# Six PSUM banks, a later sum of squares and x in pieces at the head of an encoder kernel

## The chip, the cores and the metric

The kernel runs as one program on the 8 cores of one Trainium2 chip. Each core computes one 64-frame chunk of the output (the order of chunks over cores is 0, 7, 2, 5, 1, 6, 3, 4) and recomputes what it needs of the frames before it; nothing passes between cores. The metric is the device time of the slowest core in microseconds.

## The reference

The model takes x (512 frames of 1024 numbers, float32) through two layers. Every layer has a feed-forward part, a mixer and a second feed-forward part, each behind an RMS norm:

```
def rmsnorm(x, g):
    y = xf * lax.rsqrt(jnp.mean(xf * xf, axis=-1, keepdims=True) + EPS)
    return (y * g)
def swiglu(x, w_gu, w_down):
    g, u = jnp.split(x @ w_gu, 2, axis=-1)
    return (jax.nn.silu(g) * u) @ w_down
...
h = h + 0.5 * swiglu(rmsnorm(h, ffn_norm[layer, 0]), ffn_w_gu[layer, 0], ffn_w_down[layer, 0])
```

w_gu is 1024 x 5632, w_down 2816 x 1024. The mixer of layer 0 is a gated linear recurrence (RG-LRU), that of layer 1 a windowed attention with sinks. This case is about the first feed-forward part of layer 0, which every core computes for all 512 positions of its prefix.

## The kernel before

**Layout.** Frames are columns. x is `h[128, 8, 512]`: 8 tiles of 128 features, 512 frames, 2 MB. All weights come as one stream of blocks of 128 x 1024 float32 (512 KB), block b into a place of SBUF chosen ahead of time; the first places are nine of `raw_early`, then three of `raw_more` and nine of `raw_first`.

**First feed-forward.** It has three parts of 6, 8 and 8 hidden tiles (`PARTS`). A part first runs its gate and up blocks, two for each hidden tile (block 0 gate of tile 0, block 1 up of tile 0, block 2 gate of tile 1, and so on), then eight down blocks. One block gives one output tile of 128 x 512 in one PSUM bank: bank b mod `BANKS`, with `BANKS = 4`, for the first 68 blocks.

**Split operands.** Each operand is held as a rounded head (float32r) and a rest. ScalarE writes the head of a weight block into `w_hi` (line 546), VectorE or GpSimd the rest into `w_lo` (line 439): VectorE for blocks 0 to 3, GpSimd from block 4 on. Both buffers are rings of four slots (`RING = 4`), so block 4 takes the slot of block 0. x times its gain is split the same way: `hg_hi` on ScalarE (line 549), `hg_lo` on VectorE (line 888). For each 128 rows of x TensorE then runs three matmuls (lines 1351, 1352, 1353: head by head, head by rest of x, rest by head of x), 24 in a block of 8 tiles.

**The norm.** The gained x goes into the matmuls unscaled. The factor 1/rms of each frame is applied when a bank is drained: ScalarE squares the tiles (line 555), VectorE adds them up (line 884), TensorE sums over partitions with a matrix of ones into bank 7 (line 1365, called behind block 1), ScalarE takes the root (line 559), VectorE the reciprocal (line 894), and from then on VectorE drains banks with a multiplication (line 900).

**Order on the engines.** Programs are written out by hand for each engine. ScalarE at the head: issue the parameters, then x tiles 2, 4, 6 and the tables; round tile 0 of x; round block 0's weights; tiles 1 to 7 of x; block 1's weights; eight squares with blocks 2 and 3's weights behind the fourth and the eighth; `root(0)`. VectorE follows with the rests in the same order, then `invert(0)`. SP issues x tile 0, block 0, x tiles 1, 3, 5, 7, then all other blocks. Behind that head comes the loop over hidden tiles; on ScalarE, with b the gate block of the tile:

```
act.wait_ge(drained, b + 1)
nc.scalar.activation(tmp[:, 1, :], tmp[:, 0, :], ACT.Silu).then_inc(silu_done, 1)
round_weights(b)
round_weights(b + 1)
act.wait_ge(act_product, n + 1)
```

`round_weights(b)` rounds the blocks that take the slot of block b, so b + 4 in this stretch, once block b has been used. VectorE's loop drains bank of b, drains bank of b + 1, multiplies by the Silu, and forms the rest of the product (line 961). TensorE's `ring_group(b)` waits for the drain of block b - 4, which had the same bank, and for the block's rest, and runs the block.

**After it** come the recurrence, whose matmuls use banks 0 to 7, and the later stages over the last 128 or 64 frames, in which the weights stream straight from memory into the matmuls.

Of the kernel before, what the change touches and what calls it, by code (L numbers as in the profile page):

```python
# [9 lines left out]
F32 = mybir.dt.float32  # L10
F32R = mybir.dt.float32r
ALU = mybir.AluOpType
ACT = mybir.ActivationFunctionType
# [7 lines left out]
P = 128  # L21
S = 512
D = 1024
DT = D // P
# [13 lines left out]
BLK = DT * P  # L38
HALF = BLK // 2
RING = 4  # L40
RAW_EARLY = 9
BANKS = 4
PARTS = ((0, 6), (6, 8), (14, 8))
assert sum(n for _, n in PARTS) == FT

# [45 lines left out]

TURN_BEHIND = 4


HALF_B_BEHIND = (0, 1, 0)

# [41 lines left out]
PLACE = raw_places()  # L138
LAST_IN_PLACE = [max((n for n in range(b) if PLACE[n] == PLACE[b]), default=None) for b in range(N_BLOCKS)]
LOADS = [sum(PLACE[n] == PLACE[b] for n in range(b + 1)) for b in range(N_BLOCKS)]  # L140


def chunk_ends(f):
# [48 lines left out]
def trunk_program(nc, x, params, weights, tables, out):  # L192
    with ExitStack() as ctx:
# [13 lines left out]
        def sem(name):  # L207
            return ctx.enter_context(nc.semaphore(name))

        h = sb("h", [P, DT, S])  # L210
# [3 lines left out]
        rstd, sqsum = norms[:, 0, :], norms[:, 1, :]  # L214
        sq = sb("sq", [P, 2, S])
        tmp = sb("tmp", [P, 4, S])
        tab = sb("tab", [P, T_END])
        vec = sb("vec", [P, V_END])
        ones = sb("ones", [P, P])
# [81 lines left out]
        bank = [ctx.enter_context(nc.psum_tensor(f"bank{n}", [P, S], F32)) for n in range(8)]  # L301
# [11 lines left out]
        hgv_hi, hgv_lo, actv_hi, actv_lo = (prefix(t) for t in (hg_hi, hg_lo, act_hi, act_lo))  # L313
# [13 lines left out]
        k_turned = sqsum[:, :].rearrange("p (v a t) -> p v a t", v=KV_HEADS, a=2)  # L327

        raw_loaded = {place: sem("raw_loaded_" + place[0] + str(place[1])) for place in sorted(set(PLACE))}
        x_loaded = [sem(f"x_loaded{t}") for t in range(DT)]  # L330
        params_loaded = sem("params_loaded")
        tables_loaded = sem("tables_loaded")
        consts_set = sem("consts_set")
        lru_const = sem("lru_const")
        lru_const_exp = sem("lru_const_exp")
        w_rounded = sem("w_rounded")
        w_rest_dve = sem("w_rest_dve")
        w_rest_pool = sem("w_rest_pool")
        w_used = sem("w_used")
# [75 lines left out]
        def wait_rest(engine, b):  # L415

            if rest_on_pool(b):
                engine.wait_ge(w_rest_pool, POOL_RESTS[b] + 1)
            else:
                engine.wait_ge(w_rest_dve, DVE_RESTS[b] + 1)  # L420
# [38 lines left out]
        def weight_slot(b):  # L459

            n = W_SLOT[b]
            return w_hi[:, n, :], w_lo[:, n, :]
# [9 lines left out]
        @block.sync  # L472
        def _(sp):
            def load(b):
                place = PLACE[b][0]
                if LAST_IN_PLACE[b] is not None:

                    wait_taken(sp, LAST_IN_PLACE[b])
                elif place == "act":

                    sp.wait_ge(w_used, LRU0)
                elif place == "prefix":

                    sp.wait_ge(hg_split, 2 * DT)
                    sp.wait_ge(band_copied, 1)
                elif place == "hg":

                    sp.wait_ge(w_used, XB[DT - 1] + 1)
                elif place.startswith("slot"):

                    sp.wait_ge(w_used, LAST_IN_SLOT[int(place[-1])] + 1)
                elif place == "last":

                    sp.wait_ge(y_product, len(Y_PIECES))
                for i, piece in enumerate(pieces(b)):
                    sp.dma_start(raw(b)[:, piece], weights[b, :, piece]).then_inc(
                        last_piece_loaded if i else raw_loaded[PLACE[b]], 16)

            sp.dma_start(h[:, 0, :], x[:, 0, :]).then_inc(x_loaded[0], 16)
            load(0)  # L500
            for t in range(1, DT, 2):
                sp.dma_start(h[:, t, :], x[:, t, :]).then_inc(x_loaded[t], 16)
            for b in range(1, N_BLOCKS):
                load(b)

            sp.wait_ge(out_ready, 1)
            sp.dma_start(out[:, OUT_HALVES[0], :], gained[:, 1, OUT_HALVES[0], 0:CHUNK]).then_inc(stored, 16)
# [30 lines left out]
        def _(act):  # L538
            def round_weights(b):

                for n in split_behind(b):
                    if b >= 0:
                        act.wait_ge(w_used, b + 1)
                    cols = slice(0, block_columns(n))
                    act.wait_ge(raw_loaded[PLACE[n]], 16 * LOADS[n])
                    nc.scalar.activation(weight_slot(n)[0][:, cols], raw(n)[:, cols], ACT.Copy).then_inc(w_rounded, 1)  # L546
# [16 lines left out]
            act.dma_start(vec[:, :], params).then_inc(params_loaded, 16)  # L563
            act.wait_ge(consts_set, 1)
            nc.scalar.activation(warm[:, :], ones[:, 0:1], ACT.Copy)
            for t in range(2, DT, 2):
                act.dma_start(h[:, t, :], x[:, t, :]).then_inc(x_loaded[t], 16)
            act.dma_start(tab[:, :], tables).then_inc(tables_loaded, 16)
            act.wait_ge(params_loaded, 16)
            for o in range(DT):  # L570
                act.wait_ge(x_loaded[o], 16)
                gain_head(V_FFN, o)
                if o == 0:
                    round_weights(-RING)
            round_weights(1 - RING)
            for o in range(DT):
                square(0, o)
                if o in (3, 7):
                    round_weights(2 + o // 4 - RING)
# [295 lines left out]
        def _(dve):  # L875
            def split_weights(b):
                for n in split_behind(b):
                    if not rest_on_pool(n):
                        weight_rest(dve, nc.vector, n, w_rest_dve)
# [17 lines left out]
            def drain_scaled(dst, b, g):  # L897

                dve.wait_ge(w_used, b + 1)
                nc.vector.tensor_tensor(dst, bank[g % BANKS][:, :], rstd[:, :], ALU.mult).then_inc(drained, 1)  # L900

            lc_steps = [0]

# [34 lines left out]
            for o in range(DT):  # L938
                gain_rest(0, V_FFN, o)
                if o == 0:  # L940
                    split_weights(-RING)
            split_weights(1 - RING)
            for o in range(DT):
                add_square(0, o)
# [5 lines left out]
            for part, (first, tiles) in enumerate(PARTS):  # L950
                for t in range(tiles):
                    b, n = GU1[part] + 2 * t, first + t
                    drain_scaled(tmp[:, 0, :], b, b)
                    split_weights(b)
                    drain_scaled(tmp[:, 2, :], b + 1, b + 1)
                    dve.wait_ge(silu_done, n + 1)
                    dve.wait_ge(drained, b + 2)
                    nc.vector.tensor_tensor(tmp[:, 3, :], tmp[:, 1, :], tmp[:, 2, :], ALU.mult).then_inc(act_product, 1)
                    split_weights(b + 1)
                    dve.wait_ge(act_rounded, n + 1)  # L960
                    nc.vector.tensor_tensor(actv_lo[:, t, :], tmp[:, 3, :], actv_hi[:, t, :].bitcast(F32),  # L961
                                            ALU.subtract).then_inc(act_split, 1)
                    if n == PARTS[0][1]:
                        lru_constants()
                last = part == len(PARTS) - 1
                if last:
                    nc.vector.memset(sqsum[:, :], 0.0).then_inc(sq_summed, 1)
                for o in range(DT):
                    b = DOWN1[part] + o
                    dve.wait_ge(w_used, b + 1)  # L970
                    nc.vector.scalar_tensor_tensor(h[:, o, :], bank[b % BANKS][:, :], 0.5, h[:, o, :], ALU.mult,  # L971
                                                   ALU.add).then_inc(drained, 1)
                    if last and o:
                        add_square(1, o - 1)
                        gain_rest(1, V_MIX, o - 1)
                    if not last:
                        split_weights(b)
# [361 lines left out]
        def _(pe):  # L1339
# [15 lines left out]

            def ring_group(b, k_tiles, x_hi, x_lo, ready):

                if b >= BANKS:
                    pe.wait_ge(drained, b + 1 - BANKS)
                wait_rest(pe, b)  # L1360
                group(weight_slot(b), bank[b % BANKS], k_tiles, x_hi, x_lo, ready, w_used)

            def sum_prefix_squares(norm):
                pe.wait_ge(sq_summed, 9 * (norm + 1))
# [1 line left out]
                                 ).then_inc(rms_summed, 1)  # L1366


            pe.wait_ge(consts_set, 3)
            for part, (first, tiles) in enumerate(PARTS):  # L1370
                for n in range(2 * tiles):
                    b = GU1[part] + n
                    ring_group(b, DT, hgv_hi, hgv_lo, lambda k: pe.wait_ge(hg_split, k + 1))
                    if b == 1:
                        sum_prefix_squares(0)
                for o in range(DT):
                    b = DOWN1[part] + o
                    ring_group(b, tiles, actv_hi, actv_lo, lambda k: pe.wait_ge(act_split, first + k + 1))
# [390 lines left out]
```

## Time and profile before

| what | value |
|---|---|
| median of 2 runs | 785.88 us (784.82 to 786.95) |
| the profiled execution | 785.96 us |
| its span, slowest core (7) | 783.9 us |
| spans of the 8 cores | 779.6 to 783.9 us |
| TensorE busy | 743.5 us, 95% |
| VectorE, ScalarE, GpSimd busy | 314.4, 259.3, 165.7 us |
| mean DMA rate | 211 GB/s |

The profile is of one execution; every time in its views counts from the first instruction of the core. A timeline row gives start, duration, engine, line, operation and tiles, and in brackets the idle time of the engine before it with what ended it. PE is TensorE, PEld its weight load, DVE is VectorE, ACT ScalarE, POOL GpSimd; SPq and ACTq are their queues of DMA issues. An engine's start-to-start distance is the better measure of matmul time, since matmuls overlap in the pipeline.

### The profile page before, as it was taken

The page shows a single profiled execution, that of the slowest core. Times are in us where ns is not written, and L with a number is a line of the kernel's source. Part 1 is how long each engine was busy: PE and PEld are TensorE (multiplying, and loading weights), DVE is VectorE, ACT ScalarE, POOL GpSimd, SP SyncE. Part 2 cuts the span into 40 slices and gives each one's busy share as a digit, 9 for nine tenths or more (in the row PEclk, how much of TensorE's full clock was granted, in tenths as well). Part 3 has the DMA queues.
Part 4 walks back from the last instruction along what each step waited for, and adds up shares of the span by engine and source line. Part 5 has one row for each costly group of instructions (what it writes and reads, how often), then busy time and mean ns, then how long its engine had stood idle before and what let it go on. Part 6 is the DMA issues. An engine that isn't in the chain of part 4 may idle for free.

```text
span 783.9 us, 8038 instructions; the slowest of 8 cores (779.6 to 783.9 us)
## 1 busy us (share of the span) xinstructions
PE 743.5 (95%) x3170; PEld 502.0 (64%) x3170; DVE 314.4 (40%) x434; ACT 259.3 (33%) x347; POOL 165.7 (21%) x80
## 2 busy tenths in 40 slices
PE   3899999999999999999999999999999999999775
PEld 2688788888888888878866644788443344632211
DVE  3753214533311333433667869987012113221101
ACT  4632223333221332334237685886000001310001
POOL 0074353554443544443100000000000000000000
PEclk9999999999999999999999999999999999999998
DMA  8993333323233220111792498999999999999994
GB/s 240 336 318 96 112 123 108 105 83 106 90 101 107 82 81 27 54 55 54 231 325 88 158 325 281 312 340 323 335 339 323 346 318 338 321 345 321 342 336 133
DMA packets 47604, 165.74 MB, mean 211 GB/s; under 512 B 6224, under 2 KB 6352, under 8 KB 47568
## 3 DMA queue, kind: packets, MB, share of 16 engines
q1 hardware_dynamic: 46320, 163.99, 63.4%
q10 hardware_dynamic: 1248, 1.25, 0.6%
q8 instruction: 25, 0.41, 0.2%
q14 instruction: 11, 0.09, 0.0%
HBM read 164.96 MB, written 0.26 MB: 211 GB/s over the span
## 4 chain that ended last, share of the span: by engine, by line
PE 84%; DMA 9%; DVE 3%; ACT 2%; issue 1%; SPq 1%; DVEq 0%; ACTq 0%
PE bank L1351 16%; PE bank L1353 16%; PE bank L1352 16%; PE bank L1398 8%; PE bank L1423 7%; PE bank L1437 5%; PE bank L1410 5%; DMA raw_early<-weights_dram 4%; PE bank L1467 3%; DMA raw_hg<-weights_dram 3%; PE bank L1441 2%; DMA raw_act<-weights_dram 2%; PE bank L1515 1%; PE bank L1516 1%; PE bank L1482 1%
## 5 line engine op out<-in xcount | busy, mean ns | idle before, releaser
L1351 PE MATMUL bank<-hg_hi,w_hi 128*128 128x512 f32 x416 | 164.8, 396 | 13.6 <-DVE w_lo L439 13.6
L1352 PE MATMUL bank<-hg_lo,w_hi 128*128 128x512 f32 x416 | 162.8, 391 | 0.0
L1353 PE MATMUL bank<-hg_hi,w_lo 128*128 128x512 f32 x416 | 162.7, 391 | 0.0
L1351 PEld LDWEIGHTS bank<-hg_hi,w_hi 128*128 128x128 f32 x416 | 78.6, 189 | 31.2 <-issue 13.3
L439 POOL TENSOR_TENSOR w_lo<-raw_early,w_hi 128x1024 fp32r<-128x1024 f32 x30 | 75.0, 2505 | 110.4 <-ACT w_hi L546 110.4
L1352 PEld LDWEIGHTS bank<-hg_lo,w_hi 128*128 128x128 f32 x416 | 78.7, 189 | 17.3 <-issue 1.0
L1353 PEld LDWEIGHTS bank<-hg_hi,w_lo 128*128 128x128 f32 x416 | 78.6, 189 | 16.4
L439 POOL TENSOR_TENSOR w_lo<-raw_first,w_hi 128x1024 fp32r<-128x1024 f32 (+1 forms) x27 | 62.8, 2327 | 77.6 <-ACT w_hi L546 77.6
L900 DVE TENSOR_TENSOR tmp<-bank,norms 128x512 f32<-128x512 f32 x44 | 30.2, 690 | 118.3 <-PE bank L1353 118.2
L1351 PE MATMUL bank<-act_hi,w_hi 128*128 128x512 f32 x176 | 68.7, 391 | 1.3 <-DVE act_lo L961 1.3
L1353 PE MATMUL bank<-act_hi,w_lo 128*128 128x512 f32 x176 | 68.5, 389 | 0.0
L1352 PE MATMUL bank<-act_lo,w_hi 128*128 128x512 f32 x176 | 68.5, 389 | 0.0
L519 POOL TENSOR_TENSOR rs<-mean_sq,minus_half 128x1 f32<-128x1 f32 x6 | 4.2, 701 | 264.5 <-DVE mean_sq L1182 252.4
L546 ACT ACTIVATE w_hi<-raw_early 128x1024 fp32r<-128x1024 f32 x37 | 38.6, 1052 | 60.3 <-PE bank L1353 55.1
L546 ACT ACTIVATE w_hi<-raw_first 128x1024 fp32r<-128x1024 f32 (+1 forms) x29 | 28.9, 996 | 69.0 <-PE bank L1353 69.0
L971 DVE SCALAR_TENSOR_TENSOR h<-bank,h 128x512 f32<-128x512 f32 x24 | 16.6, 692 | 85.4 <-PE bank L1353 85.4
L961 DVE TENSOR_TENSOR act_lo<-tmp,act_hi 128x512 fp32r<-128x512 f32 x22 | 42.8, 1944 | 17.4 <-ACT act_hi L593 17.4
L589 ACT ACTIVATE tmp<-tmp 128x512 f32<-128x512 f32 x22 | 13.9, 632 | 86.0 <-DVE tmp L900 86.0
L1351 PEld LDWEIGHTS bank<-act_hi,w_hi 128*128 128x128 f32 x176 | 33.0, 188 | 8.9 <-DVE act_lo L961 2.1
L1353 PEld LDWEIGHTS bank<-act_hi,w_lo 128*128 128x128 f32 x176 | 33.0, 188 | 6.9
L1352 PEld LDWEIGHTS bank<-act_lo,w_hi 128*128 128x128 f32 x176 | 33.0, 188 | 6.8
L1437 PE MATMUL bank<-w_hi,rounded_view 128*128 128x512 f32 (+1 forms) x96 | 36.2, 381 | 0.3 <-DVE rounded_view L1116 0.2
(248 smaller groups left out, 970.2 us busy)
## 6 DMA issues: line engine op xcount, KB each, us to landing
raw_early<-weights_dram SPq DMA_DIRECT2D x95, 512.0 KB, 11.1
raw_act<-weights_dram SPq DMA_DIRECT2D x53, 512.0 KB, 9.8
raw_hg<-weights_dram SPq DMA_DIRECT2D x48, 512.0 KB, 15.5
raw_more<-weights_dram SPq DMA_DIRECT2D x30, 512.0 KB, 13.4
raw_ring<-weights_dram SPq DMA_DIRECT2D x26, 512.0 KB, 13.6
h<-weights_dram SPq DMA_DIRECT2D x24, 512.0 KB, 14.5
raw_first<-weights_dram SPq DMA_DIRECT2D x22, 512.0 KB, 3.3
raw_first<-weights_dram SPq DMA_DIRECT2D x8, 384.0 KB, 16.9
```

What stands on the lines that cost most here:

```text
L439: unit.tensor_tensor(lo[:, cols], raw(b)[:, cols], hi[:, cols].bitcast(F32), ALU.subtract).then_inc(done, 1)
L546: nc.scalar.activation(weight_slot(n)[0][:, cols], raw(n)[:, cols], ACT.Copy).then_inc(w_rounded, 1)
L900: nc.vector.tensor_tensor(dst, bank[g % BANKS][:, :], rstd[:, :], ALU.mult).then_inc(drained, 1)
L961: nc.vector.tensor_tensor(actv_lo[:, t, :], tmp[:, 3, :], actv_hi[:, t, :].bitcast(F32), ALU.subtract).then_inc(act_split, 1)
L1351: nc.tensor.matmul(dst, hi, x_hi[:, k, :], start=(k == 0), stop=False)
L1352: nc.tensor.matmul(dst, hi, x_lo[:, k, :], start=False, stop=False)
L1353: mm = nc.tensor.matmul(dst, lo, x_hi[:, k, :], start=False, stop=(k == k_tiles - 1))
L1398: mm = nc.tensor.matmul(dst[n * CHUNK:(n + 1) * CHUNK, 0:cols], x[:, k, :], raw(b)[:, at:at + cols], start=(k == 0), stop=(k == DT - 1))
L1410: mm = nc.tensor.matmul(dst[n * CHUNK:(n + 1) * CHUNK, :], x[:, k0 + n, :], raw(b)[:, n * HALF:(n + 1) * HALF], start=(k0 == 0), stop=(k0 ...
L1423: mm = nc.tensor.matmul(dst[:, 0:cols], x[:, k, :], raw(b)[:, at:at + cols], start=(k == 0), stop=(k == k_tiles - 1))
L1437: nc.tensor.matmul(dst[:, 0:cols], band_x_hi[:, k, :], w[:, at:at + cols], start=(k == 0 and i == 0), stop=False)
L1467: mm = nc.tensor.matmul(gate_bank(hb, n)[:, :], raw(GATE[hb])[:, at:at + P], lru_x[:, (2 * hb + k) % 4, :], start=(k == 0), stop=(k == 1))
```

## The change

`FIRST_BANKS = 6` replaces `BANKS` for the 68 blocks of the first feed-forward, in `ring_group` and in the two drains. `sum_prefix_squares(0)` is called behind block 3 in place of block 1. x comes in five pieces, tiles 0, 1, 2-3, 4-5 and 6-7; the first is issued by SP, the other four by ScalarE, and SP goes from x tile 0 to block 0, in two halves, and on to block 1. The tables are issued by ScalarE behind the rounding of block 1. ScalarE and VectorE split the first half of block 0 behind x tile 0 and the second half behind tile 3, and TensorE waits for the first half at k = 0 and for the second at k = 4. Ahead of all blocks TensorE runs 26 matmuls of 128 x 128 ones into bank 5.

```diff
+FIRST_BANKS = 6
+WARM_MATMULS = 26
+X_PIECES = ((0, 1), (1, 2), (2, 4), (4, 6), (6, 8))
+X_PIECE = [n for n, (first, last) in enumerate(X_PIECES) for _ in range(first, last)]
...
             sp.dma_start(h[:, 0, :], x[:, 0, :]).then_inc(x_loaded[0], 16)
-            load(0)
-            for t in range(1, DT, 2):
-                sp.dma_start(h[:, t, :], x[:, t, :]).then_inc(x_loaded[t], 16)
+            for n, piece in enumerate((slice(0, HALF), slice(HALF, BLK))):
+                sp.dma_start(raw(0)[:, piece], weights[0, :, piece]).then_inc(
+                    raw_loaded[PLACE[0]] if n else first_half_loaded, 16)
             for b in range(1, N_BLOCKS):
                 load(b)
...
-            for t in range(2, DT, 2):
-                act.dma_start(h[:, t, :], x[:, t, :]).then_inc(x_loaded[t], 16)
-            act.dma_start(tab[:, :], tables).then_inc(tables_loaded, 16)
+            for n in range(1, len(X_PIECES)):
+                tiles = slice(*X_PIECES[n])
+                act.dma_start(h[:, tiles, :], x[:, tiles, :]).then_inc(x_loaded[n], 16)
             act.wait_ge(params_loaded, 16)
             for o in range(DT):
-                act.wait_ge(x_loaded[o], 16)
+                act.wait_ge(x_loaded[X_PIECE[o]], 16)
                 gain_head(V_FFN, o)
                 if o == 0:
-                    round_weights(-RING)
+                    act.wait_ge(first_half_loaded, 16)
+                    nc.scalar.activation(weight_slot(0)[0][:, 0:HALF], raw(0)[:, 0:HALF],
+                                         ACT.Copy).then_inc(first_half_rounded, 1)
+                if o == 3:
+                    act.wait_ge(raw_loaded[PLACE[0]], 16)
+                    nc.scalar.activation(weight_slot(0)[0][:, HALF:BLK], raw(0)[:, HALF:BLK],
+                                         ACT.Copy).then_inc(w_rounded, 1)
             round_weights(1 - RING)
+            act.dma_start(tab[:, :], tables).then_inc(tables_loaded, 16)
...
-                nc.vector.tensor_tensor(dst, bank[g % BANKS][:, :], rstd[:, :], ALU.mult).then_inc(drained, 1)
+                nc.vector.tensor_tensor(dst, bank[g % FIRST_BANKS][:, :], rstd[:, :], ALU.mult).then_inc(drained, 1)
...
             def ring_group(b, k_tiles, x_hi, x_lo, ready):
-                if b >= BANKS:
-                    pe.wait_ge(drained, b + 1 - BANKS)
-                wait_rest(pe, b)
-                group(weight_slot(b), bank[b % BANKS], k_tiles, x_hi, x_lo, ready, w_used)
+                if b >= FIRST_BANKS:
+                    pe.wait_ge(drained, b + 1 - FIRST_BANKS)
+                if b:
+                    wait_rest(pe, b)
+                group(weight_slot(b), bank[b % FIRST_BANKS], k_tiles, x_hi, x_lo, ready, w_used)
...
+            def first_ready(k):
+                pe.wait_ge(hg_split, k + 1)
+                if k == 0:
+                    pe.wait_ge(first_half_split, 1)
+                if k == DT // 2:
+                    wait_rest(pe, 0)
+
             pe.wait_ge(consts_set, 3)
+            for _ in range(WARM_MATMULS):
+                nc.tensor.matmul(bank[5][:, 0:P], ones[:, :], ones[:, :], start=True, stop=True)
...
-                    ring_group(b, DT, hgv_hi, hgv_lo, lambda k: pe.wait_ge(hg_split, k + 1))
-                    if b == 1:
+                    ring_group(b, DT, hgv_hi, hgv_lo, (lambda k: pe.wait_ge(hg_split, k + 1)) if b else first_ready)
+                    if b == 3:
                         sum_prefix_squares(0)
```

VectorE's program has the matching halves of block 0's rest behind tiles 0 and 3, and the other drain (line 971) takes `bank[b % FIRST_BANKS]`.

## Rows read from the trace of the kernel before

**Rows 1.** The page, its first part: busy time, share of the span, instructions.

```profile
PE 743.5 (95%) x3170; PEld 502.0 (64%) x3170; DVE 314.4 (40%) x434; ACT 259.3 (33%) x347; POOL 165.7 (21%) x80
```

**Rows 2.** The view of the cores.

```profile
core 4: 779.7 us, clock 0.996
...
core 7: 783.9 us, clock 0.996
```

**Rows 3.** TensorE's timeline on core 4: start, us, operation, idle before.

```profile
24.83 1.12 PE L1365 MATMUL bank<-norms,ones 128*128 128x512 f32 x2 [0.41 <-DVE norms L884]
```

**Rows 4.** TensorE's timeline on core 7, to block 4's first matmul.

```profile
12.35 0.76 PE L1351 MATMUL bank<-hg_hi,w_hi 128*128 128x512 f32 x1 [12.35 <-DVE w_lo L439]
12.91 0.63 PE L1352 MATMUL bank<-hg_lo,w_hi 128*128 128x512 f32 x1
13.34 0.63 PE L1353 MATMUL bank<-hg_hi,w_lo 128*128 128x512 f32 x1
...
17.18 0.42 PE L1353 MATMUL bank<-hg_hi,w_lo 128*128 128x512 f32 x1
...
21.56 0.50 PE L1351 MATMUL bank<-hg_hi,w_hi 128*128 128x512 f32 x1 [1.23 <-DVE w_lo L439]
...
26.92 0.39 PE L1353 MATMUL bank<-hg_hi,w_lo 128*128 128x512 f32 x1
28.82 1.12 PE L1365 MATMUL bank<-norms,ones 128*128 128x512 f32 x2 [1.51 <-DVE norms L884]
...
40.48 0.39 PE L1353 MATMUL bank<-hg_hi,w_lo 128*128 128x512 f32 x1
40.71 0.39 PE L1351 MATMUL bank<-hg_hi,w_hi 128*128 128x512 f32 x1
```

**Rows 5.** ScalarE's timeline on core 7, its DMA issues among it.

```profile
2.64 1.60 ACTq L568 DMA_DIRECT2D tab<-tables_dram  x1
...
15.48 1.33 ACT L549 ACTIVATE hg_hi<-h,vec 128x512 fp32r<-128x512 f32 x2 [0.75 <-DMA h<-x_dram]
17.33 0.72 ACT L549 ACTIVATE hg_hi<-h,vec 128x512 fp32r<-128x512 f32 x1 [0.51 <-DMA h<-x_dram]
19.19 1.06 ACT L546 ACTIVATE w_hi<-raw_early 128x1024 fp32r<-128x1024 f32 x1 [1.13 <-DMA raw_early<-weights_dram]
...
36.70 1.99 ACT L546 ACTIVATE w_hi<-raw_early 128x1024 fp32r<-128x1024 f32 x2
```

**Rows 6.** VectorE's timeline on core 7.

```profile
18.09 0.75 DVE L888 SCALAR_TENSOR_TENSOR hg_lo<-h,vec,hg_hi 128x512 fp32r<-128x512 f32 x1 [0.43 <-ACT hg_hi L549]
20.28 1.23 DVE L439 TENSOR_TENSOR w_lo<-raw_early,w_hi 128x1024 fp32r<-128x1024 f32 x1 [1.44 <-ACT w_hi L546]
...
24.55 1.23 DVE L439 TENSOR_TENSOR w_lo<-raw_early,w_hi 128x1024 fp32r<-128x1024 f32 x1
...
28.82 1.23 DVE L439 TENSOR_TENSOR w_lo<-raw_early,w_hi 128x1024 fp32r<-128x1024 f32 x1
32.05 3.35 DVE L894 RECIPROCAL norms<-norms 128x512 f32<-128x512 f32 x1 [2.00 <-ACT norms L559]
```

**Rows 7.** GpSimd's timeline on core 7, the first 45 us.

```profile
37.89 8.10 POOL L439 TENSOR_TENSOR w_lo<-raw_early,w_hi 128x1024 fp32r<-128x1024 f32 x3 [36.88 <-ACT w_hi L546]
```

**Rows 8.** DMA issues: count, KB each, median us from issue to landing.

```profile
tab<-tables_dram ACTq DMA_DIRECT2D x1, 260.0 KB, 13.0
```

**Rows 9.** Stretches of core 7: busy time by engine, granted clock, DMA share, GB/s.

```profile
6.00:10.00 4.00, 0.00 (x0) 0.00 (x0) 0.75 (x1) 0.06 (x1) 0.00 (x0) 1.00 0.98 242
18.00:22.00 4.00, 2.77 (x13) 1.99 (x12) 2.47 (x3) 2.15 (x4) 0.00 (x0) 1.00 0.97 349
780.00:784.00 4.00, 0.00 (x0) 0.00 (x0) 1.19 (x3) 0.00 (x0) 0.00 (x0) 0.50 0.29 66
```

**Rows 10.** The chain of waits: the second sum of squares.

```profile
385.54 0.86 PE bank L1365 x2
```

**Rows 11.** Waits of TensorE: us in total, times, longest.

```profile
PE bank L1351 <- DVE w_lo L439: 13.6, 2, 12.4
...
PE bank L1351 <- DVE act_lo L961: 1.3, 2, 0.8
```

More of the change, by code:

```diff
@@ L329, in trunk_program @@
         raw_loaded = {place: sem("raw_loaded_" + place[0] + str(place[1])) for place in sorted(set(PLACE))}
-        x_loaded = [sem(f"x_loaded{t}") for t in range(DT)]
+        x_loaded = [sem(f"x_loaded{n}") for n in range(len(X_PIECES))]
         params_loaded = sem("params_loaded")
@@ L335, in trunk_program @@
         lru_const_exp = sem("lru_const_exp")
+        first_half_loaded = sem("first_half_loaded")
+        first_half_rounded = sem("first_half_rounded")
+        first_half_split = sem("first_half_split")
         w_rounded = sem("w_rounded")
@@ L940, in _ @@
                 if o == 0:
-                    split_weights(-RING)
+                    dve.wait_ge(first_half_rounded, 1)
+                    hi, lo = (w[:, 0:HALF] for w in weight_slot(0))
+                    nc.vector.tensor_tensor(lo, raw(0)[:, 0:HALF], hi.bitcast(F32),
+                                            ALU.subtract).then_inc(first_half_split, 1)
+                if o == 3:
+                    dve.wait_ge(w_rounded, 1)
+                    hi, lo = (w[:, HALF:BLK] for w in weight_slot(0))
+                    nc.vector.tensor_tensor(lo, raw(0)[:, HALF:BLK], hi.bitcast(F32),
+                                            ALU.subtract).then_inc(w_rest_dve, 1)
             split_weights(1 - RING)
@@ L970, in _ @@
                     dve.wait_ge(w_used, b + 1)
-                    nc.vector.scalar_tensor_tensor(h[:, o, :], bank[b % BANKS][:, :], 0.5, h[:, o, :], ALU.mult,
+                    nc.vector.scalar_tensor_tensor(h[:, o, :], bank[b % FIRST_BANKS][:, :], 0.5, h[:, o, :], ALU.mult,
                                                    ALU.add).then_inc(drained, 1)
```

## The prediction

> **What bounds the kernel now.** I read the page first: TensorE is busy 95% of the span [rows 1]. An engine this full ends later by whatever delays it once. Then the view of the cores beside TensorE's timeline: core 7 issues the sum-of-squares matmul (line 1365) at 28.82 us and spans 783.9 us, core 4 issues it at 24.83 and spans 779.7 [rows 2 to 4]. What remains is 755.1 and 754.9 us, so a shift of the front reaches the end one to one, although the later streaming stage is fed by DMA (TensorE's progress frees its buffers, so the feed shifts too). The change touches only this front. The question is when block 4 starts, and at which clock.
>
> TensorE's timeline on core 7 [rows 4]: nothing until 12.35, 24 matmuls of block 0, a wait for block 1's rest, block 1 from 21.56 to 27.15 (where a next matmul would stand), 1.51 us idle, the sum at 28.82, then blocks 2 and 3 and block 4's first matmul at 40.71. The first matmuls stand 0.43 us apart, later ones 0.23 (40.48, 40.71).
>
> ScalarE, VectorE and GpSimd show what lies beside it [rows 5 to 7]. The last x tile is rounded at 17.33, block 1's raw weights at 19.19, and their rest is ready at 21.51. Then come four square additions, block 2's rest (25.78), four more additions, block 3's rest (30.05). Behind the sum runs a serial chain: root, reciprocal (32.05, 3.35 us), drain of bank 0, Silu, rounding of block 4's weights from 36.70, GpSimd's rest from 37.89, 2.7 us each, so 40.59. Block 4 starts 0.12 us later. **The 11.8 us chain behind the sum is hidden by blocks 2 and 3, with next to nothing to spare.**
>
> **The sum behind block 3.** In ScalarE's program root(0) and the wait for the drain of block 0 stand ahead of the rounding of block 4. The diff leaves those lines alone, and the weight ring keeps its four slots. With the sum behind block 3 no block is left to run beside the chain, and TensorE idles from the end of the sum to block 4. Queued behind root(0) on ScalarE are Silu and every later rounding, behind the reciprocal on VectorE every drain; GpSimd's rests wait for ScalarE, and TensorE for GpSimd. Block 4 starts 11.9 us after the sum, as before (40.71 - 28.82). The price is thus how much later the sum comes.
>
> **When the sum comes.** Let L be the landing of the last x piece. Two roundings, 1.33 us as pairs show [rows 5]; block 1's rounding and split, 2.32 (19.19 to 21.51); TensorE 0.05 later; block 1, 5.6 (21.56 to 27.15); blocks 2 and 3, 10.9 (48 x 0.2277). Together L + 20.2. The other rests don't hold this up: by the old spacing they come 4.3 and 8.5 us behind block 1's (21.51, 25.78, 30.05), and are wanted 5.6 and 11.1 behind it. Block 0 ends sooner than block 1's rest: L + 1.33 + 0.75 (rest of tile 7 [rows 6]) + 0.7 (three matmuls) = L + 2.8 against L + 3.65.
>
> **L.** Before, SP's queue carried x tile 0, block 0 and four tiles, 1792 KB, issued from 0.74 us; the last was rounded at 17.33, so 108 KB/us. Now ScalarE's queue carries the parameters and seven tiles, 68 + 1792 = 1860 KB, while SP's queue, no longer behind x, sends weights throughout. At the same rate L = 0.75 + 17.2 = 18.0. Early bound: half of the 349 GB/s of 18 to 22 us [rows 9], 170 KB/us in these units, takes 10.9 us, and some 2 us pass before packets flow: 13 to 14, call it 14. Late bound: ScalarE's own queue before, parameters, three tiles and tables, 1096 KB, landed at 2.64 + 13.0 = 15.64 [rows 5, 8], 74 KB/us: 26. I take 18.0, between the two and nearest to the row of SP's queue, which also brought as many bytes with a second queue beside it; the two-tile pieces have 4 KB rows, against the late end, and weights now compete to the last byte, against the early one.
>
> Between 6 and 10 us, with work on both queues, the core moves 242 GB/s; later, one queue alone moves 349 [rows 9]. A second queue brings no rate here. The Trainium skill, DMA: Bandwidth & Descriptors, section "Issuing engines are not separate DMA queues", says that DMAs issued by several engines run on the same 16 DMA engines and interleave, so that only issue time is saved. With an even interleave of the 242 GB/s (118 KB/us a queue) L would be 16.5 and the sum 1.5 us less than I make it.
>
> With my L the sum comes at 38.2 against 28.82: **+9.4 us**; block 4 at 50.1 against 40.7.
>
> **The clock.** TensorE idles about 10.8 us ahead of block 4. At the start it had been idle for 12.35 us, and its 11 matmuls up to 17.18 stand 0.43 us apart in place of 0.23: 2.2 us lost [rows 4]. When TensorE has stopped at the end, the granted clock reads 0.50, which is 1.2 of 2.4 GHz [rows 9]. The bounds are 0 and 2.2; I take **+2.2**, as 10.8 us idle is nearest to the 12.35.
>
> **The rest of the change.** *26 small float32 matmuls:* a 512-column one took 0.86 us [rows 10], so 128 columns are 0.22, at the low clock 0.43; 26 take 5.6 to 11.2 us from about 1 us on, under the wait for x and weights. Block 0's end is set by L, so the clock that they bring saves nothing; even ending at 12.2 they are out of the way. They would cost only if x landed before some 8 us. *Halves of block 0:* rounded and split before 9.94 and 11.03, so the first matmuls come 2 to 3 us sooner, and x paces the block again: 0. *Order on SP's queue:* block 1's weights follow block 0 in place of x tiles; 1280 KB at 108 is 12.6, before L, so the wait that ended at 19.19 is gone, which the sum above has in it. *Tables:* issued by ScalarE between block 1's rounding and the squares, at most the 1.60 us of before [rows 5]; blocks 2 and 3's rests have 1.3 and 2.6 us to spare, and the first squares run ahead of VectorE's additions: 0. The tables' first reader is the recurrent stage. *Six banks:* before, line 1351 waits for weights' and activations' rests only, never for a drain [rows 11]; two more banks serve nothing while block 4's weights are missing: 0. In the later parts TensorE has no such waits either: 0.
>
> **Sum:** 9.4 + 2.2 = +11.6 us. The profiled execution is 785.96 us with a span of 783.9 (2.1 around it), 0.08 over the median of 785.88. Span 795.5, time **797.5 us**, 1.5% slower.
>
> **Rivals.** (a) *x early, or the clock kept.* At L = 14 the sum comes at 34.2: 793.5, without the clock's price 791.3; L = 18 with the clock kept is 795.3. For: the last pieces have large rows, and no idle stretch of 10 us in mid-kernel proves a fall. Against: 242 GB/s with both queues at work. (b) *x late.* Beyond L = 22 the total passes 801.5; L = 26 gives 805.5. Its mild form: block 0's matmuls lie so thin between pieces that block 1 begins at 1.2 GHz, another 2.2 us, 799.7. For: the 74 KB/us of the same queue before. Against: its rows were 2 KB, and it ended with the tables. (c) *Not slower: the weights of block 4 don't hang on the sum.* Its place is TensorE's wait for GpSimd's rest of block 4. Were that ready when block 3 ends, block 4 would follow the sum by 1.1, at 39.3 in place of 40.7, the added banks would take it, and the clock would stay: 784.5. The case also decides if L + 20.2 is at most 28.8, so L below 8.6, which asks some 237 KB/us of one queue. Against: the order of ScalarE's lines, and 242 GB/s for the whole core in that stretch.
>
> **Chances.** Forecast (793.3 to 801.5, the stall of nearly the whole chain) 0.72; (a) below 793.3, 0.12; (b) over 801.5, 0.10; (c) 0.06. The range 790.5 to 803 takes in most of (a) and the near part of (b), and leaves out (c) and the far part of (b), some 0.12 to 0.15. About 2% is what a measurement of this kernel tells from no change, 770.2 to 801.6: faster 0.01, within 0.90, slower 0.09.
>
> **What would show it.** On TensorE one idle stretch of 10 to 11 us between line 1365 and block 4, ended by block 4's rest; the sum near 38 on the slowest core and 11.9 us ahead of block 4; the last x tiles rounded near 18; block 1 starting 3.7 us behind their landing; about 11 matmuls 0.43 us apart behind the stall; span minus the sum's start near 757.3. It is wrong if block 4 follows block 3 without a gap, if x lands before 12, or if later stages give the shift back.

## The result and the profile after

The changed kernel takes 1.0167 times the kernel before, 95% interval 1.0146 to 1.0188: slower by 1.7%, some 13 us. The profiled execution took 798.42 us with a span of 796.6, against 785.96 and 783.9. I had forecast 797.5 us. (The median of all 13 runs, 817.65 us, holds many in which two or more cores ran at a lower clock for much of the time; the ratio leaves those out.)

The view of the cores, which answers to [rows 2]:

```profile
core 0: 796.6 us, clock 0.989
...
core 4: 793.0 us, clock 0.988
core 5: 796.5 us, clock 0.981
```

Every core became slower, by 12.4 (core 3, 783.2 before, 795.6 now) to 15.3 us (core 0, 781.3 before). TensorE's waits, with us in total, times and the longest, answer to [rows 11]:

```profile
PE bank L1378 <- POOL w_lo L451: 10.4, 1, 10.4
PE bank L1378 <- DVE hg_lo L907: 6.9, 3, 3.4
```

The first is new and single: 10.4 us for GpSimd's rest of block 4. The wait of line 1365 for the squares, 1.51 us in [rows 4], is gone. The second is block 0 waiting for pieces of x. TensorE's timeline on core 0 (the lines of the three matmuls are now 1378 to 1380, the sum is 1393, the small matmuls 1406) shows the whole front:

```profile
1.06 7.79 PE L1406 MATMUL bank<-ones 128*128 128x128 f32 x52 [1.06 <-POOL minus_half L526]
8.70 0.47 PE L1378 MATMUL bank<-hg_hi,w_hi 128*128 128x512 f32 x1
...
20.50 0.50 PE L1378 MATMUL bank<-hg_hi,w_hi 128*128 128x512 f32 x1 [3.44 <-DVE hg_lo L907]
...
22.53 0.80 PE L1378 MATMUL bank<-hg_hi,w_hi 128*128 128x512 f32 x1
...
39.99 0.40 PE L1380 MATMUL bank<-hg_hi,w_lo 128*128 128x512 f32 x1
40.22 1.02 PE L1393 MATMUL bank<-norms,ones 128*128 128x512 f32 x2
51.60 0.80 PE L1378 MATMUL bank<-hg_hi,w_hi 128*128 128x512 f32 x1 [10.35 <-POOL w_lo L451]
52.19 0.63 PE L1379 MATMUL bank<-hg_lo,w_hi 128*128 128x512 f32 x1
52.62 0.63 PE L1380 MATMUL bank<-hg_hi,w_lo 128*128 128x512 f32 x1
```

The small matmuls end at 8.85 and the real ones start at full speed at 8.70, 2.3 us sooner than on that core before (11.00). Then x paces them, and block 1 begins at 22.53. The sum is issued straight behind block 3 at 40.22, and block 4 comes 11.38 us later, its matmuls 0.43 us apart. The chain of waits names what fills the gap, step by step (start, us, what):

```profile
40.39 0.88 PE bank L1393 x2
41.33 1.28 ACT L571
42.62 0.69 ACT norms L571
43.34 3.37 DVE norms L913
46.73 0.70 DVE tmp L919
47.57 0.43 issue
47.99 1.05 ACT w_hi L558
49.18 2.38 POOL w_lo L451
51.60 0.80 PE bank L1378
```

ScalarE's table load, root, reciprocal, drain, Silu (it lies in the piece up to 47.99), block 4's head, block 4's rest: the serial chain, with nothing beside it. The stretches of core 0 (columns as in [rows 9]) show the clock and the work:

```profile
18.00:21.70 3.70, 1.20 (x5) 0.98 (x6) 1.86 (x3) 2.76 (x5) 0.00 (x0) 1.00 0.97 342
21.70:25.20 3.50, 3.35 (x8) 2.17 (x8) 3.19 (x5) 2.48 (x5) 0.00 (x0) 0.51 0.98 315
25.20:40.00 14.80, 14.80 (x67) 12.21 (x66) 5.40 (x7) 3.55 (x6) 0.00 (x0) 1.00 1.02 333
40.00:51.00 11.00, 1.25 (x4) 0.37 (x2) 5.80 (x5) 6.29 (x7) 1.82 (x1) 0.76 0.80 257
51.60:55.60 4.00, 4.00 (x9) 3.14 (x10) 3.21 (x4) 2.87 (x4) 3.98 (x2) 0.50 0.42 141
```

Behind the stall the granted clock is 0.50, 1.2 GHz, for 4.0 us. It is 0.51 a first time at 21.7 to 25.2, after the thin block 0, so block 1 starts slowly on this core too. The 3.7 us before hold one idle stretch of 3.44 us, the wait for the last piece of x.

### The profile page after: what moved, and what is told of

Read it like the earlier page. It is cut to its first block, busy times and chain, and to the rows that moved or that the text cites. A ratio compares the mean times of both kernels' runs of the same rounds, so it can differ in the third digit from the quotient of the medians.

```text
span 796.6 us, 8143 instructions; the slowest of 8 cores (793.0 to 796.6 us)
## 1 busy us (share of the span) xinstructions
PE 751.8 (94%) x3222; PEld 509.7 (64%) x3222; DVE 313.4 (39%) x435; ACT 258.9 (33%) x348; POOL 165.7 (21%) x80
## 4 chain that ended last, share of the span: by engine, by line
PE 84%; DMA 9%; DVE 3%; ACT 2%; issue 1%; POOL 0%; ACTq 0%; DVEq 0%; POOLq 0%
PE bank L1378 17%; PE bank L1380 17%; PE bank L1379 17%; PE bank L1435 7%; PE bank L1460 7%; PE bank L1474 5%; PE bank L1447 5%; PE bank L1504 3%; DMA raw_act<-weights_dram 3%; DMA raw_early<-weights_dram 3%; DMA raw_hg<-weights_dram 2%; PE bank L1478 2%; DMA h<-x_dram 2%; PE bank L1552 1%; PE bank L1553 1%; PE bank L1519 1%
## 5 line engine op out<-in xcount | busy, mean ns | idle before, releaser
L1378 PE MATMUL bank<-hg_hi,w_hi 128*128 128x512 f32 x416 | 165.3, 397 | 17.4 <-POOL w_lo L451 10.4
## 6 DMA issues: line engine op xcount, KB each, us to landing
raw_early<-weights_dram SPq DMA_DIRECT2D x94, 512.0 KB, 10.8
raw_hg<-weights_dram SPq DMA_DIRECT2D x48, 512.0 KB, 15.5
```

Source lines behind the costliest of these rows:

```text
L1378: nc.tensor.matmul(dst, hi, x_hi[:, k, :], start=(k == 0), stop=False)
```

## Experiments

The theory: the loss is the serial chain behind the sum, which had blocks 2 and 3 beside it and now has none, since block 4's weights are rounded behind it; the clock adds about 2 us. Rivals: the new transfers cost it (1), or the six banks do (2). The experiments ran on three other chips (e1 to e4, e5 to e8, and e0 with e9 to e11), on each of which the kernel before takes 791.4 to 791.9 us; each ratio is to the kernel before on the same chip. A label's number, e1 and so on, names an experiment below.

**The parts one by one.** First the changed kernel with only the sum put back.

```diff
-                    if b == 3:
+                    if b == 1:
                         sum_prefix_squares(0)
```

> The changed kernel with the sum of squares called behind block 1 again; six banks, x pieces, halves of block 0 and the 26 small matmuls stay. Theory (the loss is the serial chain behind the sum, which lost the cover of blocks 2 and 3): the sum comes when the eighth square is added, 28.8 to 29.8 us as in the changed kernel's VectorE rows (26.66 + 3.07 on core 0), blocks 2 and 3 follow without a gap, block 4 starts 11.9 us behind the sum, no idle stretch over 1.6 us and no slow matmuls behind it; spans 783 to 785.5, time 785 to 787.5, ratio 0.999 to 1.002. Rival 1 (the new order of the transfers costs the time): 795 or more, as the changed kernel. Rival 2 (six banks cost it): 795 or more.

Ratio 1.0031 (1.0018 to 1.0044). Eleven of the 13 us are gone, with no stall behind the sum. The sum comes at 29.0 to 31.0 us, a little later than I expected, and the ratio is above my 1.002. Then the kernel before with the sum behind block 3 and nothing else:

> The kernel before with one edit: the sum of squares is called behind block 3. Four banks, old order of x. Theory: block 1 starts as before (19 to 21.6 us by core), the sum comes 16.5 us later (35.5 to 38.1), TensorE idles 10.3 us, block 4 starts 11.4 us behind the sum with some ten matmuls 0.43 us apart; the slowest core spans 38.1 + 756.5 = 794.6, time 796 to 797.5, ratio 1.012 to 1.016. Rivals 1 and 2 (transfers or banks make the loss): 786 to 788.

Ratio 1.0149 (1.0131 to 1.0167). TensorE on its slowest core, 7:

```profile
37.73 1.02 PE L1365 MATMUL bank<-norms,ones 128*128 128x512 f32 x2
49.14 0.77 PE L1351 MATMUL bank<-hg_hi,w_hi 128*128 128x512 f32 x1 [10.38 <-issue]
```

The same 10.4 us of idleness with four banks and the old transfers (the view finds no releaser here and prints "issue"; the 11.4 us to block 4 are those of the changed kernel). The sum stands at 35.6 to 37.7 us, as expected, on seven cores; on core 5 x landed late, the last tile rounded at 19.39, and the sum came at 41.93. **Moving one call is most of the loss; rivals 1 and 2 fall as its main cause.** Six banks alone, the edit of `FIRST_BANKS` applied to the kernel before:

> The kernel before with six banks in the first feed-forward and nothing else. Theory: no wait for a drain stood on TensorE, and block 4's weights hold it anyway, so the same time: ratio 0.999 to 1.001, block 4 at the same 11.9 us behind the sum. Rival 2: a loss of several microseconds. Another rival: block 4 no longer needs the drain and starts earlier, a gain of up to 0.5 us.

Ratio 1.0017 (1.0006 to 1.0028). The transfers alone (pieces, two queues, halves of block 0, tables later; four banks, sum behind block 1, no small matmuls):

> The changed kernel's transfers alone: x in pieces on ScalarE's queue, block 0 in halves, tables later; four banks, sum behind block 1, no small matmuls. Theory: the last x piece lands near 18 on all cores, no earlier than before on core 7 (17.3) and 1 to 3 us later than before on the cores where x came early (13 to 15); the sum at 28.8 to 29.8, spans 783.5 to 785.5, ratio 0.999 to 1.002. Rival 1: the ratio of the changed kernel, 1.015. Against the kernel with small matmuls and six banks (sum behind block 1) it should differ by under 0.5 us, since the squares set the sum.

Ratio 1.0021 (1.0011 to 1.0031). What such small ratios mean needed a run of the kernel before against itself:

> The kernel before, once more, under another name. It sets what a difference of nothing looks like on this chip and gives its front there: sum of squares at 25 to 30 us, block 4 11.9 us behind it, no clock fall. Ratio 0.999 to 1.001. If it comes out at 1.002, the 1.002 to 1.003 of the three small edits (banks alone, transfers alone, sum back behind block 1) mean nothing; if at 1.000, the added lateness of x (1 to 2 us on the fast cores) is what they show.

Ratio 1.0001 (0.9991 to 1.0012). Its sum of squares comes at 27.5 us in the mean of the cores, 29.5 at the latest. With the transfers alone it comes at 29.9 and 31.2, with the sum put back (e1) at 29.7 and 30.9. That makes 1.4 to 2.4 us, 0.2 to 0.3%, as large as the ratios: the new transfers cost it by bringing the last x later. (e0 ran on another chip than the two. The banks alone, e3, have the old transfers on the same chip: 27.8 in the mean, 30.0 at the latest, so 0.9 to 2.1 us. Each is one execution, so the single microseconds are rough.) The banks' 1.0017 has no such place: its sum comes within half a microsecond of e0's, its three waits up to block 4 are those of before, and its later stages take as long. It is above my 1.001 and above the control, and I leave it open, as chance in when x lands or as something the views don't show.

**How much cover.** The kernel before with the sum behind block 2:

```diff
-                    if b == 1:
+                    if b == 2:
                         sum_prefix_squares(0)
```

> The kernel before with the sum of squares behind block 2, so that one block covers the chain in place of two. Theory: the sum comes 3.8 us later than before (11.1 us behind block 1's start in place of 7.3), block 3 runs beside the chain, TensorE idles 10.35 - 5.46 = 4.9 us ahead of block 4, which starts 11.4 us behind the sum: 3.3 us later than before. If 5 us of idleness leave the clock alone the ratio is 1.004; if the clock falls, some ten matmuls at 0.43 us follow and it is 1.007. Rival (the stall is no matter of cover but of the sum's place as such): the full 10 us of idleness and 1.015.

Ratio 1.0067 (1.0050 to 1.0083). On core 6 the last matmul of block 3 stands at 40.80 and the next block's first at 46.13:

```profile
40.80 0.39 PE L1353 MATMUL bank<-hg_hi,w_lo 128*128 128x512 f32 x1
46.13 0.77 PE L1351 MATMUL bank<-hg_hi,w_hi 128*128 128x512 f32 x1 [4.94 <-issue]
46.69 0.63 PE L1352 MATMUL bank<-hg_lo,w_hi 128*128 128x512 f32 x1
```

The idle stretch is 4.93 to 4.97 us on every core: the chain less the one block that still runs beside it. On every core 7 to 13 matmuls behind it stand 0.43 us apart. In its stretches the granted clock is 0.50 behind it:

```profile
46.10:49.70 3.60, 3.57 (x9) 2.86 (x10) 3.19 (x4) 2.49 (x4) 3.58 (x2) 0.50 1.02 325
50.00:55.00 5.00, 5.00 (x23) 4.09 (x23) 2.62 (x2) 0.83 (x3) 4.51 (x2) 1.00 0.96 332
```

So, on all eight cores, 4.9 us of idleness took the clock as surely as 10.35 did, and the higher of my two figures came true. One block of cover is the difference between 0.7% and 1.5%.

**The clock's share.** The changed kernel with the stall filled:

```diff
+                if b == 4:
+                    for _ in range(FILL_MATMULS):          # 42
+                        nc.tensor.matmul(bank[5][:, 0:P], ones[:, :], ones[:, :], start=True, stop=True)
                 if b:
                     wait_rest(pe, b)
```

> The changed kernel with 42 more small matmuls (128 x 128 ones into bank 5) between block 3's sum and the wait for block 4's rest: at full clock 42 x 0.215 = 9.0 us, under the 10.35 us of the stall. Theory: block 4 starts as in the changed kernel 11.4 us behind the sum, but its matmuls stand 0.23 us apart from the first, so 2.0 us less: ratio 1.014 against 1.0167. Rival (the idle stretch itself is all of the loss, the slow matmuls are hidden later): ratio unchanged, 1.016 to 1.017. If the filling held block 4 up, its first matmul would come later than 11.5 us behind the sum.

Ratio 1.0134 (1.0119 to 1.0149). TensorE on core 3 (line 1390 is the added small matmuls, 1397 the sum, 1379 to 1381 the three matmuls):

```profile
39.75 1.02 PE L1397 MATMUL bank<-norms,ones 128*128 128x512 f32 x2
40.61 9.54 PE L1390 MATMUL bank<-ones 128*128 128x128 f32 x84
51.13 0.50 PE L1379 MATMUL bank<-hg_hi,w_hi 128*128 128x512 f32 x1 [0.98 <-POOL w_lo L452]
51.47 0.40 PE L1380 MATMUL bank<-hg_lo,w_hi 128*128 128x512 f32 x1
51.70 0.39 PE L1381 MATMUL bank<-hg_hi,w_lo 128*128 128x512 f32 x1
```

Block 4 still starts 11.38 us behind the sum, and its matmuls are 0.23 us apart. The clock's share of the loss is the difference of the ratios, 1.0167 - 1.0134 = 0.0033 or 2.6 us (0.0034 to the next kernel, on the same chip), though the intervals touch; by the slow matmuls it is 2. No core of this run has a slow matmul behind the sum. Small matmuls pay here, behind a wait. The changed kernel without its leading 26:

> The changed kernel without its 26 small matmuls. Theory: x paces block 0 and the rest of block 1 releases block 1, whatever the clock, so block 1 starts at the same distance (3.0 us) behind the rounding of the last x tiles and the sum 16 to 17.5 us behind that; ratio to the kernel before within 0.002 of the changed kernel's 1.0167. Rival (the leading matmuls are worth the slow first matmuls they replace): 2 us slower than the changed kernel, ratio 1.019 or more.

Ratio 1.0168 (1.0147 to 1.0188), against 1.0167 with them. It rests on two executions, on another chip than the 1.0167, so a microsecond either way would not show. At the head they buy nothing that can be seen, as x sets the end of block 0.

**Taking the weights out from behind the chain.** The changed kernel, ScalarE's program edited:

```diff
+            for b in range(3):
+                round_weights(b)
             act.wait_ge(consts_set, 2)
             root(0)
+            round_weights(3)
...
-                    round_weights(b)
-                    round_weights(b + 1)
+                    if b >= 4:
+                        round_weights(b)
+                        round_weights(b + 1)
```

> The changed kernel with the rounding of the weights of blocks 4 to 7 taken out from behind the drains: ScalarE rounds 4, 5 and 6 ahead of root(0), as soon as blocks 0, 1 and 2 are used, and 7 right behind it. Sum behind block 3, six banks, x pieces and small matmuls as changed. Theory (the stall is block 4's weights waiting for the chain): block 4 follows the sum by 1.1 us with no idle stretch, blocks 4 and 5 go into the two added banks while the chain runs, no slow matmuls; block 4 at 39 to 42 us against 36.7 to 40.7 before on the first chip, ratio 0.998 to 1.003. Rival (the drains or the banks hold block 4): the stall stays, ratio 1.015 or more.

Ratio 1.0004 (0.9994 to 1.0014). The stall is gone; TensorE on core 7 (1397 is the sum, 1382 block 4's first matmul):

```profile
39.75 1.02 PE L1397 MATMUL bank<-norms,ones 128*128 128x512 f32 x2
40.21 0.80 PE L1382 MATMUL bank<-hg_hi,w_hi 128*128 128x512 f32 x1
```

This kernel still calls the sum behind block 3. **It was not the sum's place that cost 13 us but that place together with block 4's weights behind the root.** And here the six banks have work. With four:

> The kernel with early weights (blocks 4 to 7 rounded ahead of the drains, ratio 1.0004), but with four banks. Theory: the weights no longer hold block 4, and now the drain of bank 0 does, 7.2 us behind the sum (46.26 + 0.69 against 39.75 in that kernel): TensorE idles 6.2 us, then the clock costs 1.5 to 2, so about 8 us more, ratio 1.009 to 1.012. Rival (the six banks never matter, also with early weights): 1.000.

TensorE on core 3:

```profile
39.61 1.02 PE L1397 MATMUL bank<-norms,ones 128*128 128x512 f32 x2
46.86 0.80 PE L1382 MATMUL bank<-hg_hi,w_hi 128*128 128x512 f32 x1 [6.23 <-DVE tmp L923]
```

Ratio 1.0130 (1.0112 to 1.0148). The stall is the forecast 6.23 us and its releaser now the drain, 7.25 us behind the sum (core 3). The ratio is 10 us above that of six banks where I had put 7 to 9. The two ran on different chips, and here the sum came later (39.8 in the mean and 41.5 at the latest, against 39.0 and 39.8): block 1 runs in part at the low clock on five cores in place of two, as described in the next section.

**Making x come earlier.** In the kernel with early weights and six banks, x tiles 4 and 5 now go on SP's queue, ahead of block 1, and ScalarE's loop skips them:

```diff
+X_ON_SP = (3,)
...
+            for n in X_ON_SP:
+                tiles = slice(*X_PIECES[n])
+                sp.dma_start(h[:, tiles, :], x[:, tiles, :]).then_inc(x_loaded[n], 16)
             for b in range(1, N_BLOCKS):
                 load(b)
```

> The kernel with early weights, and x tiles 4 and 5 issued by SP behind block 0 and ahead of block 1, so that no weights from block 1 on compete with x: 1280 KB on SP's queue, 1348 KB on ScalarE's. Theory (x was late because ScalarE's queue shared the DMA engines with weights nobody waited for): the last x tiles are rounded near 14 to 15 in place of 18.4 to 19.1, the sum comes near 34 to 35 in place of 38.3 to 39.8, nothing else changes: ratio 0.993 to 0.996. Rival (a queue's own rate, 108 KB/us, sets the landing, with or without competitors): ScalarE's 1348 KB still take until 13, so nearly the same; apart they come by x rounded at 17 or later if neither holds and the memory side limits both: ratio 0.999.

Ratio 0.9967 (0.9955 to 0.9978), **faster than both kernels**. The sum comes at 36.3 us in the mean of the cores (39.0 with the early weights alone). I had expected 34 to 35 and at most 0.996. On core 3, the slowest, ScalarE rounded three tiles from 16.25 on and the last at 18.10:

```profile
16.25 1.95 ACT L565 ACTIVATE hg_hi<-h,vec 128x512 fp32r<-128x512 f32 x3 [2.37 <-DMA h<-x_dram]
17.68 0.36 ACTq L600 DMA_DIRECT2D tab<-tables_dram  x1
18.10 0.71 ACT L565 ACTIVATE hg_hi<-h,vec 128x512 fp32r<-128x512 f32 x1
```

What it waited for at 16.25 was the piece on SP's queue, 14.1 us from issue to landing. That makes 1280 KB on this queue in 15.5 us, 83 KB/us, and on no core did this piece land before 13.3, where 108 KB/us would give 12.6: the rival of a queue's own rate does not hold. Nor were the weights gone. Core 3 moved 243 GB/s over the first 16 us, 3.9 MB, of which x, the parameters and block 0 are 2.7 MB. So x landed at 13 to 16 us, and the edit gave some 3 us of the 5 I had counted on. Whether the fewer weights beside x or the fewer bytes on ScalarE's queue gave them is not shown, as the edit changes both. Last, the same without the small matmuls:

> The kernel with early weights and x on both queues, without the 26 small matmuls. Theory: block 0 begins at 8 to 10 us at 1.2 GHz and x still releases its last tiles, so the end of block 0 moves by less than 1 us, but with x early the slow matmuls may reach into block 1: 0 to 1.5 us more than with them, ratio 0.000 to 0.002 higher. Rival: they are worth the whole 2.2 us now.

Ratio 0.9960 (0.9943 to 0.9977), the same within the intervals. At the head they are worth nothing that shows, even with x earlier.

## Why the prediction was right, and where it was not

**The stall: right.** Forecast 10.8 us of idleness ended by block 4's rest; it is 10.35 on every core, with that releaser. Block 4 came 11.38 us behind the sum in place of 11.9. I had taken the old distance, in which TensorE itself, not the rest, was last; and GpSimd's first rest takes 2.38 us, not the mean of 2.7 that [rows 7] gives over three. This step was 0.5 us too dear.

**The cover: right and shown.** Two blocks beside the chain, one and none gave 1.000, 1.0067 and 1.0149 (e0, e6, e2), and the early weights took the stall away (e8).

**L: right within half a microsecond on the core forecast.** The last pair was rounded from 18.49 on core 7, forecast 18.0, and from 17.75 to 19.44 over the cores. The row of SP's queue, 108 KB/us, was the right one to take: 1860 KB by then make 100 to 109. It is no constant of a queue, though, since e10 gives 83 on its slowest core, so it is partly luck that it fitted this mix of transfers as well. The Trainium skill, DMA: Bandwidth & Descriptors, section "Issuing engines are not separate DMA queues", says that DMAs issued by several engines run on the same 16 DMA engines and interleave. The trace agrees: x moved at 105 KB/us on core 7 with a queue nearly its own, against 108 before, and the transfers alone made the kernel 0.2% slower (e4). With my even split of the 242 GB/s it would have come at 16.5; no core was that early.

**L + 20.2: wrong on half of the cores.** The sum should stand 19.6 us behind the start of the last tile's rounding. It does on cores 1, 2, 4 and 6 (19.4), but on cores 3 and 7 it is 20.3, on core 0 20.7 and on core 5 21.5. I had block 1 released by its own weights' rest, at full clock. On those four cores the clock had fallen within block 0. TensorE had stood idle for 2.2 to 3.4 us there before the last two tiles, on the other four for 0.9 to 1.6. Stretches of core 5:

```profile
17.00:20.00 3.00, 0.36 (x2) 0.00 (x0) 0.35 (x1) 1.10 (x2) 0.00 (x0) 0.89 0.96 337
20.00:22.00 2.00, 1.54 (x4) 1.26 (x5) 1.85 (x3) 2.00 (x4) 0.00 (x0) 0.50 1.05 326
22.00:24.00 2.00, 2.00 (x6) 1.55 (x5) 1.79 (x4) 0.98 (x3) 0.00 (x0) 0.50 0.91 326
24.00:26.00 2.00, 2.00 (x6) 1.57 (x5) 1.84 (x3) 2.00 (x4) 0.00 (x0) 0.50 1.02 311
```

and of core 1:

```profile
17.00:20.00 3.00, 1.65 (x7) 0.98 (x7) 1.39 (x3) 1.81 (x3) 0.00 (x0) 1.00 1.02 396
20.00:22.00 2.00, 1.62 (x7) 0.96 (x7) 1.85 (x3) 1.52 (x3) 0.00 (x0) 1.00 0.99 342
```

On core 5 the granted clock is 0.50, 1.2 GHz, through the end of block 0 and into block 1. Core 1, which had worked 1.65 us between 17 and 20 us where core 5 worked 0.36, shows 1.00 throughout. That is the mild form of rival (b), for which I had allowed 2.2 us; it cost 0.8 to 2.0. The term is mis-sized by that much on those cores. On the latest one, core 5, this and x, 0.9 later than forecast, put the sum at 40.98, not 38.2.

**The clock behind the stall: right in kind, near in size.** 2.2 forecast. Behind the stall 7 to 11 matmuls stand 0.43 us apart in place of 0.23, by core, so 1.4 to 2.2 us (10 of them on core 0). From the sum to the end the cores take 1.3 us more than before in the mean (756.3 against 755.0), which with the 0.5 us shorter distance to block 4 makes 1.8, but cores 3 and 4 show next to nothing of it and core 6 takes 2.4 more. Filling the stall gave 2.6 back with a wide interval. My argument that 10.8 us idle is like 12.35 was sound but not needed: 4.94 suffice.

**One to one to the end: right.** Span minus the sum's start was to be 757.3; it is 755.0 to 757.9 over the cores (753.7 to 756.4 before).

**The total: 0.9 us off, by errors of opposite sign.** On the slowest core, 0, the sum came at 40.22, 2.0 us later than forecast, and the rest took 756.4, 0.9 less. The single steps are less exact than the total.

**The edits at nothing: nothing speaks against it for the small matmuls (e5) and the tables (on core 0 blocks 1 to 3 run without a gap from 22.53 to the sum), but it is not shown for the banks (e3, 1.0017, unexplained).** The banks served nothing in this change, as forecast, and were worth 10 us where block 4's weights were there (e8 against e9). The transfers were not at nothing in my sum, but inside L, and that holds.

Rival (a) fell: x was not early, the clock not kept. Rival (c) fell: the weights of block 4 do hang on the sum. It described, though, what early weights do: e8 runs without the stall, at 1.0004, a little above the 0.998 that (c) was priced at, as x comes later.

## What to carry to other kernels

Before moving a step later on a full engine, list what runs beside the chain that it starts, and subtract: 11.4 us of chain with two blocks, one block and none beside it left 0, 4.9 and 10.4 us of idleness. More buffers of one kind help only when every other thing that the next block needs (here its rounded weights) is out from behind the same chain; then the banks were worth 10 us, before that nothing. A transfer that everything waits for is worth issuing ahead of one that nobody waits for yet: it gained 0.4% here (e8 to e10), though which part of that edit did it is open.

## What the runs showed of the hardware

TensorE's clock fell after 4.94 us of idleness, from 1.00 to 0.50 in the granted clock. In the changed kernel it also fell on cores 0, 3, 5 and 7 within a thin block 0 whose longest idle stretch was 2.4 to 3.4 us (core 0: busy 1.20 us of the 3.7 before 21.7). Behind the stalls of the changed kernel, e2, e5, e6 and e9, 7 to 14 matmuls ran slowly before it came back, by core. Between 650 and 770 us cores 6 and 7 of the changed kernel had a granted clock of 0.89, and TensorE was busy 116 us there against 107 to 110 on the other six. The kernel before shows the same on another chip (e0: 0.87 and 0.88, 110 to 113 us against 103 to 105), so it does not come from the change.
